# A trunk layer: the first conditioning third and u's product by channel chunks

### What does this kernel compute?

```python
def trunk_layer(x, c, s5_re0, s5_im0, ret0, offset, p):
    mod = jax.nn.silu(c) @ p['w_ada'] + p['b_ada']
    sh1, sc1, gt1, sh2, sc2, gt2 = jnp.split(mod, 6, axis=-1)
    n = modulate(rmsnorm(x, p['norm1']), sh1, sc1)
    proj = n @ p['w_in']
    offsets = np.cumsum(IN_SPLITS)[:-1].tolist()
    u, q, k, v, g, gate_a, gate_b = jnp.split(proj, offsets, axis=-1)
    y_a, s5_re, s5_im = s5_mixer(u, s5_re0, s5_im0, p['s5_a_re'], p['s5_a_im'], p['s5_log_dt'],
                                 p['s5_b_re'], p['s5_b_im'], p['s5_c_re'], p['s5_c_im'],
                                 p['s5_d'], p['s5_w_glu'], p['s5_b_glu'])
    y_b, ret_s = retention_mixer(q, k, v, ret0, offset)
...
    merged = jax.nn.sigmoid(gate_a) * y_a + jax.nn.sigmoid(gate_b) * y_b
    x = x + gt1[:, None, :] * (merged @ p['w_out'])
    n2 = modulate(rmsnorm(x, p['norm2']), sh2, sc2)
    x = x + gt2[:, None, :] * hmoe(n2, p['w_rg'], p['b_rg'], p['w_re'], p['b_re'],
                                   p['w1'], p['w3'], p['w2'])
```

### What was edited?

The first third is loaded in four chunks of 256 channels, each with the shift and scale of these channels over all inputs (1 KB pieces of a row of the panel, four DMAs to a chunk), and a quarter of panel `in 0` behind each; a chunk's load from the third on waits until the chunk two before it is multiplied. Per chunk: conditioning product, bias, transpose, modulation of 256 channels, and u's product over these two blocks of 128 channels into four banks; the next chunk's transposes and conditioning product stand between the two blocks. x is scaled on VectorE instead of ScalarE, the power that it needs stands earlier on GpSimd, and the clearing of `pq` later. Leading and lesser rows, and the two halves of panel `in 1`, are made piece by piece; VectorE's S5 preparation of the B matrices stands between the chunks, that of the C matrices behind the first split weights. Four of the eight B transposes, the lag matrices and the first inputs move between split products 0 to 4.

```diff
+        def ada0_chunk(i):
+
+            return at((2, 3, 1, 3)[i] * PANEL, 4, 2, 2, 256)
+
+        U_BANKS = (5, 6, 7, 4)
...
-            def ada_part(j):
-
-                if j == 0:
-                    turn(("ada", 0))
-                o = ps[turns["ada", 0][0]]
-                panel_arrived(pe, ("ada", 0, j))
-                for k in (2 * j, 2 * j + 1):
-                    for c in range(4):
-                        ins = mm(o[32 * c:32 * c + 32, :], condT[:, k, :],
-                                 panel(("ada", 0, j), 2, 2048)[:, k % 2, 512 * c:512 * c + 512], start=k == 0, stop=k == KD - 1)
-                if j < 3:
-                    ins.then_inc(S["ada_read"], 1)
-                else:
-                    filled(ins, ("ada", 0))
+            def ada0(i):
+
+                o = turn(("ada0", i), 0)
+                for k in range(KD):
+                    if k % 4 == 0:
+                        pe.wait_ge(S[f"ada0_in{2 * (i % 2) + k // 4}"], 32 * (i // 2 + 1))
+                    for v in range(2):
+                        for b in range(2):
+                            n = 32 * (2 * v + b)
+                            ins = mm(o[n:n + 32, 0:128], condT[:, k, :], ada0_chunk(i)[:, k // 2, k % 2, v, 128 * b:128 * b + 128],
+                                     start=k == 0, stop=k == KD - 1)
+                filled(ins, ("ada0", i))
+
+            def ada0T(i):
+
+                copied(pe, ("ada0", i))
+                transposes(("ada0T", i), [(0, 128, 128, modrow[:, 0, 128 * i:128 * i + 128])], 1)
+
+            def xT(i):
+
+                transposes(("xT", "P", i), [(256 * n + 128 * t, 128, 128, x_in[:, t, 128 * (2 * i + n):128 * (2 * i + n) + 128])
+                                            for n in range(2) for t in range(2)], 2)
+                transposes(("xT", "S", i), [(128 * n, 128, 128, x_in[:, 2, 128 * (2 * i + n):128 * (2 * i + n) + 128])
+                                            for n in range(2)], 3)
...
-            for j in range(3):
-                ada_part(j)
+
+            def u_products(k, blocks):
+
+                if k % 2 == 0:
+                    pe.wait_ge(S["prompt_xT"], k // 2 + 1)
+                    copied(pe, ("xT", "S", k // 2))
+                    pe.wait_ge(u_in[k // 2 % 2], 16 * (k // 4 + 1))
+                else:
+                    copied(pe, ("xT", "P", k // 2))
+                wv = panel(("in", 0), KD, 512)
+                for c in blocks:
+                    if k == 0:
+                        turn(("u", c), U_BANKS[c])
+                    ins = mm(ps[U_BANKS[c]][:, 0:NTOK], wv[:, k, 128 * c:128 * c + 128], nT[:, k, :], start=k == 0, stop=k == KD - 1)
+                    if k == KD - 1:
+                        filled(ins, ("u", c))
+                if k % 2 and k < KD - 1 and blocks[-1] == 3:
+                    ins.then_inc(S["u_read"], 1)
+
+            ada0(0)
             pe.wait_ge(S["xn_ready"], T)
-            for g in range(2):
-                prompt_transposes("xT", x_in, g, 1 + g)
-            for g in range(2):
-                stream_transposes("xT", x_in, g, 4 + g)
-            ada_part(3)
-            prompt_transposes("xT", x_in, 2, 3)
-            adaT(0, 6)
-            prompt_transposes("xT", x_in, 3, 7)
-            panel_arrived(pe, ("in", 0))
+            xT(0)
+            ada0T(0)
+            for i in range(4):
+                u_products(2 * i, range(4))
+                if i < 3:
+                    xT(i + 1)
+                    ada0(i + 1)
+                u_products(2 * i + 1, range(2))
+                if i < 3:
+                    ada0T(i + 1)
+                u_products(2 * i + 1, range(2, 4))
+            last_turn["in", 0] = ("u", 3)
...
-            u_chunks(0, (0, 6))
-            b_transposes(0, 3)
-            u_chunks(2, (4, 7))
-            b_transposes(3, 8)
-            within_chunks(0)
-            chunk_inputs(0)
-            for a in range(1, 4):
-                within_chunks(a)
+                                           for n in range(4)], g % 4)
+
+            b_transposes(0, 4)
...
-                if j in (0, 1, 3):
-                    chunk_inputs({0: 1, 1: 2, 3: 3}[j])
-                if j in (2, 4, 6, 9):
-                    y_sum({2: 0, 4: 1, 6: 2, 9: 3}[j])
+                if j == 0:
+                    b_transposes(4, 8)
+                if j in (1, 2, 3, 4):
+                    chunk_inputs(j - 1)
+                if j == 2:
+                    for a in range(4):
+                        within_chunks(a)
+                    y_sum(0)
+                if j in (4, 5, 6):
+                    y_sum(j - 3)
...
+            def ada0_load(i):
+
+                if i >= 2:
+                    multiplied(sp, ("ada0", i - 2))
+                for j in range(4):
+                    of = A["p_ada"][j, :, :].rearrange("p (q c) -> p q c", q=4)[:, :, 256 * i:256 * i + 256]
+                    to = ada0_chunk(i)[:, j].rearrange("p k v c -> p (k v) c")
+                    sp.dma_start(to, of).then_inc(S[f"ada0_in{2 * (i % 2) + j // 2}"], 16)
+
+            def u_load(i):
+
+                part = slice(1024 * i, 1024 * i + 1024)
+                if i >= 2:
+                    sp.wait_ge(u_in[i % 2], 16)
+                sp.dma_start(at(0, PANEL)[:, part], A["p_in"][0, :, part]).then_inc(u_in[i % 2], 16)
+
+            bias_load(0)
+            for i in range(4):
+                ada0_load(i)
+                u_load(i)
+                if i == 0:
+                    bias_load(1)
+                    sp.dma_start(bbpad, A["bb"]).then_inc(S["bc_in"], 16)
...
+            act.wait_ge(S["cond_in"], 16)
+            run(A_(condT, condraw, ACT.Silu), "silu_c")
...
-            act.wait_ge(S["row_rstd"], 1)
-            for t in range(T):
-                run(A_(x_in[:, t, :], x_in[:, t, :], ACT.Copy, scale=stat[:, 48 + t:49 + t]), "xn_ready")
...
+            modulate(0)
+            act.wait_ge(S["bc_in"], 16)
+            compact(bbraw, bbpad, "bb_ready")
+            modulate(1)
+            leading_rows(0)
+            modulate(2)
+            leading_rows(1)
+            modulate(3)
+            leading_rows(2)
+            leading_rows(3)
...
-            run(cp(high1, nT), "n1_high")
-            leading_parts(("in", 1))
-            b_out(0, 3)
+            first_leading_parts(0)
+            first_leading_parts(1)
+            act.wait_ge(S["bc_in"], 32)
+            compact(ctraw, ctpad, "ct_ready")
+            b_out(0, 4)
             u_out(0)
-            u_out(1)
-            b_out(3, 8)
-            decays(0)
-            u_out(2)
-            for a in range(4):
-                toep_out(a)
-            leading_parts(("in", 2))
-            u_out(3)
...
+                if j == 0:
+                    b_out(4, 8)
+                    u_out(1)
+                    decays(0)
+                if j == 1:
+                    leading_parts(("in", 2))
+                    u_out(2)
+                if j == 2:
+                    u_out(3)
+                    for a in range(4):
+                        toep_out(a)
+                if j in (2, 3, 4):
+                    decays(j - 1)
+                if j in (4, 5, 7, 8):
+                    z_out({4: 0, 5: 1, 7: 2, 8: 3}[j])
...
+            def modulate(i):
+
+                ks = slice(2 * i, 2 * i + 2)
+                o = multiplied(dve, ("ada0", i))
+                if i % 2 == 0:
+                    dve.wait_ge(S[f"adab_in{i // 2}"], 64)
+                run(tt(modrow[:, 0, 128 * i:128 * i + 128], o[:, 0:128], adab[:, 128 * i:128 * i + 128], ADD), frees=("ada0", i))
+                o = multiplied(dve, ("ada0T", i))[:, 0:128].rearrange("p (v b s) -> p v b s", v=2, b=2)
+                run(stt(scsh[:, 1, ks, :], o[:, 1, :, 0:NCOND], 1.0, bc(vecs[:, V_N1 + 2 * i:V_N1 + 2 * i + 2], 2, NCOND), ADD, MUL))
+                run(nc.vector.tensor_copy(scsh[:, 0, ks, :], o[:, 0, :, 0:NCOND]), frees=("ada0T", i))
+                o = multiplied(dve, ("xT", "S", i))[:, 0:256].rearrange("p (k b f) -> p k b f", k=2, f=FRAMES)
+                smp = nT[:, ks, SEQ:NTOK].rearrange("p k (b f) -> p k b f", f=FRAMES)
+                run(tt(smp, o, bc(scsh[:, 1, ks, 1:NCOND], 3, FRAMES), MUL))
+                run(tt(smp, smp, bc(scsh[:, 0, ks, 1:NCOND], 3, FRAMES), ADD), frees=("xT", "S", i))
+
+            def lesser_rows(i):
+
+                dve.wait_ge(S["n1_high"], i + 1)
+                if i < 3:
+                    dve.wait_ge(S["u_read"], i + 1)
+                else:
+                    multiplied(dve, ("u", 3))
+                run(tt(nTlow[:, 2 * i:2 * i + 2, :], nT[:, 2 * i:2 * i + 2, :], high1[:, 2 * i:2 * i + 2, :], SUB), "n1_split")
...
+            x_mean_squares()
+            dve.wait_ge(S["row_rstd"], 1)
+            for t in range(T):
+                run(ts(x_in[:, t, :], x_in[:, t, :], stat[:, 48 + t:49 + t], None, MUL), "xn_ready")
+            modulate(0)
...
+            modulate(1)
...
             b_by_lag(0, SUB)
```

(149 more changed lines are left out.)

45 lines of the change are left out of this document (13 added, 32 removed).

### Where does the old version spend its time?

One profiled execution on the slowest core, in us unless ns is written; L12 is line 12 of the kernel. 1 busy time (PEld: TensorE's weight loads), 2 busy tenths in 40 slices (PEclk: granted clock), 3 DMA queues, 4 the chain that ended last, 5 costly groups with the idle time before them and its releaser, 6 DMA issues.

```text
span 681.6 us, 9039 instructions
## 1 busy us (share of the span) xinstructions
PE 619.2 (91%) x3577; PEld 386.3 (57%) x3577; DVE 298.4 (44%) x438; ACT 202.1 (30%) x384; POOL 104.0 (15%) x139
## 2 busy tenths in 40 slices
PE   1789999999999989999999999989999999778894
PEld 0257888876676767676887788634434443223331
DVE  5799879426316576332775926600000000000026
ACT  5378824323334213103001226022212212212212
POOL 6890000002000321001000000211111112110101
PEclk9989999999999999999999999899999999999998
DMA  9952130279755657675163967899999999999972
GB/s 367 424 190 94 48 123 16 112 261 371 272 182 227 239 180 299 249 270 190 56 242 122 416 255 276 348 361 422 413 422 421 419 420 420 418 422 421 380 292 92
DMA packets 30701, 190.03 MB, mean 279 GB/s; under 512 B 5867, under 2 KB 6639, under 8 KB 15556
## 3 DMA queue, kind: packets, MB, share of 16 engines
q1 hardware_dynamic: 21444, 168.55, 62.0%
q0 software_dynamic: 7920, 18.18, 7.4%
q10 hardware_dynamic: 1296, 2.73, 1.0%
HBM read 183.19 MB, written 16.40 MB: 293 GB/s over the span
## 4 chain that ended last, share of the span: by engine, by line
PE 74%; DMA 16%; DVE 4%; SPq 2%; issue 2%; ACT 1%; POOL 0%; DVEq 0%; ACTq 0%; POOLq 0%
PE bank L535 35%; PE bank L901 12%; DMA weights<-in_p_up 10%; PE bank L931 5%; DMA weights<-in_p_ada 4%; PE bank L633 3%; PE bank L513 2%; PE bank L484 2%; DMA working<-in_p_ada 2%; PE bank L544 2%; SPq L1133 1%; PE bank L621 1%; PE bank L874 1%; PE bank L603 1%; PE bank L588 1%
## 5 line engine op out<-in xcount | busy, mean ns | idle before, releaser
L535 PE MATMUL bank<-parts,parts 128*128 128x512 f32 x1080 | 259.1, 398 | 3.7 <-DVE working L1782 2.0
L535 PEld LDWEIGHTS bank<-parts,parts 128*128 128x128 f32 x1080 | 200.3, 188 | 62.4 <-issue 13.5
L1986 DVE TENSOR_TENSOR working<-working,bank 128x256 f32<-128x256 f32 x16 | 6.7, 420 | 190.2 <-ACT working L1447 190.2
L901 PE MATMUL bank<-weights,working 128*64 128x512 f32 x320 | 71.6, 594 | 6.5 <-DMA weights<-in_p_up 6.5
L901 PEld LDWEIGHTS bank<-weights,working 128*64 128x64 f32 x320 | 26.0, 137 | 50.0 <-issue 44.5
L1678 DVE TENSOR_TENSOR parts<-weights,parts 128x4096 fp32r<-128x4096 f32 (+1 forms) x10 | 40.0, 3998 | 31.4 <-ACT parts L1263 31.3
L901 PE MATMUL bank<-working 128*64 128x512 f32 x192 | 43.1, 594 | 5.0 <-DMA working<-in_p_up 5.0
L931 PE MATMUL bank<-weights,working 128*64 128x512 f32 x176 | 40.3, 597 | 6.2 <-issue 4.5
L1466 ACT ACTIVATE working<-bank,working 128x512 f32<-128x512 f32 x32 | 20.4, 685 | 58.3 <-PE bank L931 58.3
L1447 ACT ACTIVATE working<-bank 128x256 f32<-128x256 f32 x16 | 6.2, 384 | 95.9 <-PE bank L901 95.8
L1263 ACT CAST parts<-weights 128x4096 fp32r<-128x4096 f32 x9 | 32.6, 3625 | 5.2 <-DMA weights<-in_p_in 3.6
(11 more groups left out here) (303 smaller groups left out, 718.4 us busy)
## 6 DMA issues: line engine op xcount, KB each, us to landing
weights<-in_p_up SPq DMA_DIRECT2D x18, 2048.0 KB, 24.6
weights<-in_p_in SPq DMA_DIRECT2D x11, 2048.0 KB, 9.4
weights<-in_p_down SPq DMA_DIRECT2D x10, 2048.0 KB, 19.5
working<-in_p_up SPq DMA_DIRECT2D x8, 2048.0 KB, 22.9
working<-in_p_ada SPq DMA_DIRECT2D x12, 1024.0 KB, 6.4
working<-in_p_down SPq DMA_DIRECT2D x10, 1024.0 KB, 22.1
weights<-in_p_ada SPq DMA_DIRECT2D x4, 2048.0 KB, 19.0
working<-in_p_up SPq DMA_DIRECT2D x8, 1024.0 KB, 25.5
```

Of the source, the lines that this page charges most:

```text
L535: ins = mm(o[:, :], x[:, k, 128 * t:128 * t + 128], w[:, k, lo:lo + 512], start=k == 0 and n == 0, stop=k == kt - 1 and n == 2)
L901: ins = mm(ps[2 + u][64 * e:64 * e + 64, :], xgT[:, u, k, 64 * e:64 * e + 64], up_places[place][e][:, o_:o_ + 512], start=k == 0, stop=k = ...
```

### How fast was the old version?

| | |
|---|---|
| median time, us | 683.48 |
| profiled execution, span, us | 681.6 |
| TensorE busy (matmul) | 619.2 us, 91% |
| VectorE busy | 298.4 us, 44% |
| ScalarE busy | 202.1 us, 30% |
| GpSimd busy | 104.0 us, 15% |
| DMA | 190.03 MB, mean 279 GB/s |

### What was expected?

Bound by arrivals, then TensorE, before the first split product: starting near 55 us, with 11 us of moved work, compares to 66 to 70 instead of 74; less slowness and waits, 4.3 us won, 679.2 us, range 675.5 to 682.5.

### Faster or slower?

Change in run time: +1.3%.

The changed kernel takes 692.71 us (median of four runs, 689.87 to 695.28) against 683.70 us for the kernel before measured beside it: ratio 1.0127, 95% interval 1.0096 to 1.0159. It is slower, and outside the range that was given. All ratios leave out executions more than 1.5% above the fastest of the same kernel, which are only the two longest of the last experiment. The profiled execution is one of the two shorter ones: 689.87 us, span 688.0 us, 6.4 us more than the span of 681.6 us before.

The account below looks back on a forecast made before the run.

Parts of the forecast that it names:

- the range that was given: Whole kernel: 675.5 to 682.5 us, around a predicted 679.2 us.
- Time won ahead of the first split product should reach the end.: From the first split product (74.00 us) to 170 us TensorE waits for nothing, so earlier gains should last.
- the sign: Whole kernel: faster by over 0.2% 0.76, within 0.2% 0.11, slower 0.13.
- About 4.3 us won in all.: Whole kernel: net gain of 4.3 us, after moved work, slower early products and a possible wait near the fourth S5 sum.
- a term that the forecast put at nothing: Start of the kernel: VectorE's small operations still end at 15.45 us, with no gain there.
- The forecast's own terms for the end of u's product: From 22 us: product 21 to 23, three conditioning chunks at 1.92, transposes about 2.5, waits 1 to 3; ends near 53.
- The work moved behind the first split product: S5 transposes, lag matrices and first inputs, paid behind the first split products: 11 us in the comparison with 74 us.
- The waits from the start of u's product on: TensorE waits 1 to 3 us during u's product, and perhaps a microsecond for VectorE near the fourth S5 sum.
- such slowness as a risk for the first products of u: First products of u may run slow, as one conditioning part did: 3.64 us early against 1.92 later.
- The way to the other side that was named: Busy VectorE delays chunk modulation, then states and weight splits; TensorE waits more than it won: about 686 us.

Follow-up runs that it names:

- the last experiment: The kernel before with 137 more long-satisfied waits in TensorE's program, spread over the 18 split products: 687.10 us over ten runs, ratio 1.0033.

### Why was the prediction wrong?

**The main cause.** The change made the kernel slower because it lengthened TensorE's program, by 393 instructions. A jump near the end, over code that these inputs never run, then had to wait for its target's code: 5.3 us of idle time where there was none, and 2.25 us more because the next eight products ran at 1.2 GHz (5.95 us instead of 3.70). These two are more than the whole 6.4 us between the traced executions, since the changed kernel was still 1.2 us ahead at the last expert product. Two runs that alter only code that is never executed show it from both sides. With half of the skipped body left out, the changed kernel fell from 692.71 to 685.14 us and the wait vanished. With 64 products added to the skipped body, the kernel before rose from 683.46 to 692.18 us, with a wait of 5.23 us. That the wait is for code is read from these runs and from the DMA queues: in each of the three kernels that wait there, a packet of code begins to move 2.7 to 3.1 us before TensorE's next product.

The Trainium skill (Runtime: NRT & Kernel Launch, Instruction fetch mechanics) says that code is fetched ahead in sequence in blocks of 256 instructions, and that a taken branch whose target lies outside the two blocks at hand must wait for a fetch. By that rule the traces agree: counted from the head of the program, the jump ended one block on in the three kernels with the branch that show no wait and two blocks on in the three that show one (5.3, 5.23 and 2.85 us). In two of the runs only the target moved: from 29.5 to 30.5 blocks with the longer body, and the wait came; from 31.1 to 30.6 with the shorter one, and it went. The branch stood still, at 28.4 and at 30.0. That the blocks are counted from the head is an assumption; the packets of code, 29 for 7626 instructions and 31 for 8019, fit blocks of about this size.

**"Time won ahead of the first split product should reach the end."** The 0.6 us won by 150 us did reach the last expert product, as 1.2 us. The step failed behind it: the prediction took unchanged code to cost the same, and had no term for where that code stands. That is the error which set the sign.

**"About 4.3 us won in all."** This was too much even without the jump. The early part came out near the forecast: u's product began at 19.93 us (about 22 forecast) and the first split product at 56.73 (55 forecast). The two early microseconds come from a term that the forecast put at nothing: it let VectorE's small operations end at 15.45 us, and they ended at 12.29. One of them had taken 3.37 us and ended 0.03 us behind GpSimd's clearing of `pq`; with that clearing moved, it took 0.17 us. That it was held up by the clearing is read from these ends, which lie within 0.03 us of each other in all four traces with the old front; no run moved the clearing alone.

The forecast's own terms for the end of u's product add up to 52.3 to 56.3 us, of which it took 53; the product ended at 54.73 us. Two terms were mis-sized. The work moved behind the first split product was put at 11 us and measured 12.7: transposes 1.94 us, one more set of chunk inputs 1.76, lag matrices about 9.0. The waits from the start of u's product on were put at 1 to 3 us and one more; they measured 7.95 us (0.66 + 0.22 + 1.93 + 0.41 + 0.66 + 0.26 + 1.51 + 2.30). VectorE's S5 preparation holds up a chunk's modulation (1.93 us), a bank is not yet copied by ScalarE (1.51 us), and the last S5 state comes late (2.30 us). TensorE's idle time up to 150 us was 22.4 us before and 22.7 us after: the wait for weights was cut up, not filled.

**What the front is worth.** With half of the skipped body left out, and so without the wait at the jump, the changed kernel is still slower by 0.30% (0.06% to 0.54%), not faster; with the whole branch left out it is slower by 0.40% (0.16% to 0.64%). The old front reached the second conditioning third at 150.13 to 150.18 us in three traces and at 148.61 us in a fourth, where the first 32 products of u took 10.56 us instead of 12.25. The chunked front did so at 149.60, 150.71 and 152.94 us in three traces in which nothing executed differs up to there. The waits are alike in these three; between the first and the last, nearly all of the 3.34 us is products of u that ran slower: 4.66 us instead of 2.82 for the first eight, 5.73 instead of 4.28 for twelve more, these at a granted clock of 0.66. The prediction named such slowness as a risk for the first products of u; the profiled changed kernel escaped it. So its lead of 0.6 us there is within what varies from one execution to another.

Besides, about a quarter of its runs (three of ten without the branch, three of twelve with the short body) took some 5 us longer. One such run was traced: TensorE waited 3.2 us for a load of retention states that landed 8.37 us after its issue, the three split products behind it took 18.39 us instead of 17.00, and from 150 us to the router it took 5.6 us longer than the profiled changed kernel (150.71 to 432.90, against 149.60 to 426.17). The runs of 694.99 and 695.28 us may be of that kind; they were not traced. Whether that load is late in the other longer runs too, and why, was not tried.

**The way to the other side that was named** was VectorE's delay of the modulation, the states and the weight splits, with more waits than were won. It put the time at about 686 us. Such waits are real and ate the gain, and without the wait at the jump the kernel does come out there (685.14 and 686.00 us). But they did not make the loss of 9 us: TensorE's idle time up to 150 us was the same as before.

### What carries over to other kernels?

A change at the start can cost time at the end by moving code: when a wait appears under "issue" right behind a branch, count where branch and target stand, and test by lengthening or shortening the code that is jumped over. Keep a body that is jumped over near the end of a long program short: a jump of fewer than 256 instructions cannot end two such blocks on, whatever the length ahead of it. Putting the body elsewhere was not tried. When a long wait is cut into chunks, add up the idle time of the bottleneck engine up to a point that both kernels pass with the same work done; an earlier start of the first product says little. And where the forecast gain is smaller than what one stage varies by between executions, here up to 3.3 us, a single trace does not show it.

### What did the runs show of the hardware?

- While GpSimd cleared 128x5120 elements (4.32 to 8.69 us), a VectorE operation on 128x16 elements took 3.37 us instead of 0.17 and ended at 8.72 us; two others of that size, just ahead of it, took 0.17 us beside the same clearing.
- A taken jump of some 280 instructions on TensorE cost nothing that the trace shows in one position and 2.85 to 5.3 us in another. Leaving the branch out of the kernel before changed its time by a ratio of 1.0014 (0.9993 to 1.0035).
- After 5.3 us of such idle time the granted clock was 0.50 (660 to 665 us), and the eight products behind it took 5.95 us instead of 3.70: the wait cost 2.25 us more than it lasted. Behind the waits of 5.23 and 2.85 us the eight products took 6.28 and 5.37 us, so 2.58 and 1.67 us more.
- In the three kernels that waited, TensorE's next product came 2.7 to 3.1 us after a packet of code began to move, whether the whole wait was 5.30, 5.23 or 2.85 us.
- Waits that have long been satisfied are not free at the head of a program: 119 instructions of that kind put TensorE's first product off from 12.2 to 17.8 us. The transfer that they wait on had landed at 4.9 us, so one takes at most some 0.11 us (12.9 us over 119, an estimate). Between split products, 137 of them cost nothing that shows: the last down product ended at 657.00 us, against 657.78 without them.
